# Moving the latents' input projection, the prompt's ranking and the grouping of the latent tiles in a two-layer trunk kernel

**Profiler page.** How to read it: one execution, slowest core, us unless ns; L and a number is a source line. 1 busy time by engine, 2 the same in 40 slices (tenths; PEclk the granted TensorE clock), 3 DMA queues, 4 the chain that set the end, 5 groups by cost and what they waited for, 6 DMA issues and landing times.

```text
span 4149.6 us, 32638 instructions
## 1 busy us (share of the span) xinstructions
PE 2942.8 (71%) x9247; PEld 1520.7 (37%) x9247; DVE 3047.3 (73%) x6149; ACT 1414.3 (34%) x4109; POOL 1613.3 (39%) x1309
## 2 busy tenths in 40 slices
PE   6699756875877844757768877776787677755665
PEld 2365342444522311423446323344355533222222
DVE  1406779978897847697778886978797898666666
ACT  1213323522233312235522332542464233332222
POOL 0001332434544524344333553434544454444443
PEclk8798887987999966877879988888998899888888
DMA  9143897989998999899999999999999999999998
GB/s 363 57 169 144 330 397 271 344 338 357 416 393 368 396 404 382 329 396 404 366 381 403 406 382 390 385 386 419 411 408 410 419 407 381 422 422 414 418 422 365
DMA packets 222322, 1521.91 MB, mean 367 GB/s; under 512 B 29757, under 2 KB 33537, under 8 KB 48822
## 3 DMA queue, kind: packets, MB, share of 16 engines
q0 software_dynamic: 186912, 1366.06, 81.3%
q1 hardware_dynamic: 35230, 153.77, 9.4%
HBM read 1516.49 MB, written 3.24 MB: 366 GB/s over the span
## 4 chain that ended last, share of the span: by engine, by line
DMA 29%; PE 29%; DVE 24%; issue 8%; POOL 4%; ACT 4%; DVEq 1%; SPq 1%; PEldq 0%; PEld 0%; ACTq 0%
DMA core_ring<-in_l_uv,core_experts 24%; PE sum_rows L1985 7%; DVE core_ring L1945 7%; DVE core_yv L1960 5%; POOL core_ring L1928 4%; PE sum_rows L2262 2%; PE j_in_ps L490 2%; PE s1c_query_pq L1699 1%; PE s1b_in_ps L490 1%; DMA s0a_h_w<-in_l_peer_wq 1%; DMA layer_slot<-in_l_uv,core_experts 1%; PE j_query_pq L1699 1%; DMA mod_w<-in_l_w_mod 1%; PE s0b_out_po L629 1%; DVEq L159 1%
## 5 line engine op out<-in xcount | busy, mean ns | idle before, releaser
L1928 POOL DMA_INDIRECT core_ring<-in_l_uv,core_experts x1209 | 1515.2, 1253 | 2111.3 <-PE sum_rows L1985 974.9
L1985 PE MATMUL sum_rows<-core_ring,core_diag 128*128 128x512 f32 x2820 | 1533.8, 689 | 600.6 <-ACT core_diag L1974 477.1
L1945 DVE CUSTOM_DVE_ANT_0 core_ring<-core_ring,core_hc 128x1024 f32<-128x1024 f32 x1209 | 1465.0, 1223 | 583.0 <-DMA core_ring<-in_l_uv,core_experts 408.3
L1985 PEld LDWEIGHTS sum_rows<-core_ring,core_diag 128*128 128x128 f32 x2820 | 576.1, 217 | 1482.6 <-ACT core_diag L1974 792.2
L1968 ACT ACTIVATE core_wt<-core_wt 128x1 f32<-128x1 f32 x1280 | 256.3, 200 | 1660.0 <-DVE core_wt L1945 1566.8
L1960 DVE SCALAR_TENSOR_TENSOR core_yv<-core_ring,core_wt,core_yv 128x1024 f32<-128x1024 f32 x494 | 632.7, 1281 | 22.6 <-ACT core_wt L1971 22.1
L1971 ACT ACTIVATE core_wt<-core_wt,core_gates 128x1 f32<-128x1 f32 x1280 | 376.8, 294 | 41.6
L1974 ACT ACTIVATE core_diag<-core_ident,core_wt 128x128 f32<-128x128 f32 x705 | 283.1, 401 | 23.0
L1985 PE MATMUL sum_rows<-layer_slot,layer_diag 128*128 128x512 f32 x184 | 107.6, 715 | 44.8 <-ACT layer_diag L1974 34.0
L2262 PE MATMUL sum_rows<-core_ring 128*128 128x416 f32 x320 | 117.8, 528 | 5.2 <-DVEq L159 4.1
L1945 DVE CUSTOM_DVE_ANT_0 layer_slot<-layer_slot,core_hc 128x1024 f32<-128x1024 f32 x71 | 86.9, 1224 | 44.0 <-DMA layer_slot<-in_l_uv,core_experts 29.8
(11 more groups left out here) (778 smaller groups left out, 3293.4 us busy)
## 6 DMA issues: line engine op xcount, KB each, us to landing
mod_w<-in_l_w_mod SPq DMA_DIRECT2D x16, 2048.0 KB, 12.5
core_ring<-in_l_uv,core_experts POOLq DMA_INDIRECT x1209, 11.9
core_ring<-in_l_w_mod POOLq DMA_DIRECT2D x6, 2048.0 KB, 11.0
s_mix_pr<-in_l_w_in SPq DMA_DIRECT2D x5, 1664.0 KB, 11.0
core_ring<-in_l_w_in POOLq DMA_DIRECT2D x5, 1664.0 KB, 10.5
p_h_w<-in_l_peer_wq SPq DMA_DIRECT2D x16, 512.0 KB, 4.5
s0a_h_w<-in_l_peer_wq SPq DMA_DIRECT2D x16, 512.0 KB, 12.9
s0b_h_w<-in_l_peer_wq SPq DMA_DIRECT2D x16, 512.0 KB, 8.0
```

The lines of the kernel that those rows point to most:

```text
L1928: nc.gpsimd.indirect_dma_start(self.slots[r], None, core.a[f"l{layer}_uv"], bass.IndirectOffsetOnAxis(ap=self.experts[:, t, n:n + 1], axis ...
L1945: nc.vector.tensor_tensor_reduce(self.slots[r][:, 0:D], self.slots[r][:, 0:D], self.hc[:], 1.0, 0.0, ALU.mult, ALU.add, self.wt[:, r:r + 1 ...
L1985: mm = nc.tensor.matmul(self.py[:, c * 512:(c + 1) * 512], self.diags[r], self.slots[r][:, D + c * 512:D + (c + 1) * 512], start=(at == 0) ...
```

**Timings so far.**

| what | value |
|---|---|
| time, median of 3 runs | 4137.85 us (4133.88 to 4142.95) |
| profiled execution: its own time, its span | 4151.75 us, 4149.6 us |
| busy share: TensorE, VectorE, ScalarE, GpSimd | 71%, 73%, 34%, 39% |
| moved by DMA in all | 1521.91 MB, mean 367 GB/s |
| of that the gathers' queue | 1366.06 MB, 81.3% of the 16 engines' span |
| mean DMA rate: 0 to 104, 104 to 208, 208 to 312 us | 363, 56, 170 GB/s |
| mean DMA rate: 376 to 480, 480 to 590, 590 to 690 us | 323, 369, 336 GB/s |
| prompt's ranking on VectorE, five operations of 16 rows each | 3.3 + 4.3 + 4.3 + 3.2 + 4.2 us |
| early latent projection, matmuls from 200 to 380 us | 288 of 320, 104.7 us |

**Reference program.**

```python
def peer(h, w_q, keys, u, v):                       # h: tokens x 1024
    qh = (x @ w_q).reshape(T, 8, 2, 128)
    s = jnp.einsum('thcd,hcnd->thcn', qh, keys)
    s1, i1 = lax.top_k(s[:, :, 0], 16)
    s2, i2 = lax.top_k(s[:, :, 1], 16)
    cand = (s1[..., :, None] + s2[..., None, :]).reshape(T, 8, 256)
    top_s, top_pos = lax.top_k(cand, 16)
    experts = jnp.take_along_axis(cidx, top_pos, axis=-1)
    gates = jax.nn.softmax(top_s, axis=-1)
    act = jax.nn.gelu(jnp.einsum('thkd,td->thk', u[experts], x))
    return jnp.einsum('thk,thkd->td', gates * act, v[experts])

for li in range(2):                                 # first for the prompt, then for the latents
    h = rms_norm(x, n1) * (1 + sc1) + sh1
    x = x + g1 * mixer[li](h)                       # li 0: h @ w_in (1024 x 2080), GLA || pooling, @ w_out
    x = x + g2 * peer(rms_norm(x, n2) * (1 + sc2) + sh2, w_q, keys, u, v)
```

**Modification.** The latents' norm and projection leave `Early` and become a stage of their own (`s0`) behind the prompt's selection. The prompt's scores are taken row by row in the query stage, and ranked there by VectorE. The other three latents of layer 0 are split into one (`s0b`) and two (`s0c`), each with its output projection, queries and selection. In the attention stages, the copies of the transposed probabilities from PSUM go from VectorE to ScalarE. Rates are set anew.

```diff
@@ program
-            ahead = Ahead(core, latents)
-            first_experts(core, "p0", 0, 0, EARLY_RATES, ahead)
+            first_experts(core, "p0", 0, 0, EARLY_RATES, ranked=True)
             early.finish()
             core.fill = bg
             bg.allow(1)
+            ahead = Ahead(core, latents)
...
+            layer0_rows(core, "s0", latents, pr, None, (), FIRST_RATES, ahead.load)
             la, st = m.sb("la", [P, LATENT_TILES, 2 * QK]), m.sb("st", [P, 2, LATENT_TILES, 2, DV])
             latent_decay_stage(core, "s0_decay", latents, pr, la, st, ahead, FIRST_RATES["decay"])
             layer0_mix(core, "s0a", latents, [0], pr, la, st, constants, (BAND_FIRST, BAND_AFTER), FIRST_RATES)
-            first_experts(core, "s0a", first, 0, FIRST_RATES, None, 2, env["h"][:, others[0], :])
+            first_experts(core, "s0a", first, 0, FIRST_RATES, 2, env["h"][:, others[0], :])
             bg.allow(2)
-            layer0_mix(core, "s0b", latents, [1, 2, 3], pr, la, st, constants, (BAND_AFTER, BAND_BEFORE), REST_RATES)
-        other_experts(core, "s0b", latents[1:], 0, 1, REST_RATES)
+            layer0_mix(core, "s0b", latents, [1], pr, la, st, constants, (BAND_AFTER, BAND_BEFORE), SECOND_RATES)
+            first_experts(core, "s0b", latents[1], 0, SECOND_RATES, 2, env["h"][:, latents[2], :])
+            bg.allow(3)
+            layer0_mix(core, "s0c", latents, [2, 3], pr, la, st, constants, (BAND_AFTER, BAND_BEFORE), REST_RATES)
+        other_experts(core, "s0c", latents[2:], 0, 2, REST_RATES)
@@ rates
-FIRST_RATES = {"norm": (2.0, PE_4, 5), "decay": (2.0, PE_8, 0), "gla": (1.6, PE_6, 4), "pool": (2.0, PE_2, 4),
-               "out": (1.7, PE_0, 3), "query": (1.0, PE_0, 2), "select": (0.8, PE_8, 3)}
-REST_RATES = {"norm": (3.0, PE_4, 5), "gla": (2.0, PE_6, 4), "pool": (2.0, PE_2, 4), "out": (1.75, PE_0, 3), "query": (2.0, PE_0, 2),
-              "first select": (1.5, PE_8, 3), "select": (2.1, PE_8, 3)}
+FIRST_RATES = {"norm": (2.0, PE_4, 5), "in": (1.9, PE_0, 4), "decay": (2.0, PE_8, 0), "gla": (1.6, PE_6, 4), "pool": (2.0, PE_2, 4),
+               "out": (1.7, PE_0, 3), "query": (1.0, PE_0, 2), "select": (1.1, PE_8, 3)}
+SECOND_RATES = {"gla": (2.0, PE_6, 4), "pool": (2.0, PE_2, 4), "out": (1.9, PE_0, 3), "query": (1.15, PE_0, 2), "select": (1.8, PE_8, 3)}
+REST_RATES = {"gla": (2.0, PE_6, 4), "pool": (2.0, PE_2, 4), "out": (1.9, PE_0, 3), "query": (1.25, PE_0, 2),
+              "first select": (2.0, PE_8, 3), "select": (2.1, PE_8, 3)}
@@ Early.load (GpSimd's queue)
-            pool.wait_ge(self.mod_mm, chunks)
-            pool.dma_start(self.scale, broadcast_row(mods[c, D:2 * D])).then_inc(self.rows_in, 16)
-            pool.dma_start(self.shift, broadcast_row(mods[c, 0:D])).then_inc(self.rows_in, 16)
-            for n in range(5):
-                if n >= 2:
-                    pool.wait_ge(self.mm_done, (n - 1) * len(self.tiles))
-                pool.dma_start(self.w[n % 2], a["l0_w_in"][n]).then_inc(self.w_in[n % 2], 16)
...
-            pool.wait_ge(self.out_done, 5 * len(self.tiles))
+            for i in range(len(self.rows)):
+                pool.wait_ge(self.stored[i], 16)
@@ query_stage, TensorE (with ranking)
+            def score(n):
+                if n == 0:
+                    pe.wait_ge(keys_in, 32)
+                pe.wait_ge(qT_done, n + 1)
+                nc.tensor.matmul(ranking.scores[:, n, :], qT[:, n, 0:P], keys[:, n * NKEYS:(n + 1) * NKEYS], start=True, stop=True
+                                 ).then_inc(ranking.scored, 1)
...
+                if n and ranking:
+                    score(n - 1)
@@ query_stage, VectorE (with ranking)
+            def rank(first):
+                rows = range(first, first + ROWS_AT_ONCE)
+                dve.wait_ge(ranking.scored, first + ROWS_AT_ONCE)
+                for j in rows:
+                    x = nc.vector.max(ranking.vals[:, j, 0:8], ranking.scores[:, j, :])
+                order(x)
...
+                if ranking and n >= ROWS_AT_ONCE + 1 and (n - 1) % ROWS_AT_ONCE == 0:
+                    rank(n - 1 - ROWS_AT_ONCE)
+            if ranking:
+                rank(HC - ROWS_AT_ONCE)
@@ select_stage (without the five ranking steps where ranking is given)
+    UNITS = 21 if ranking is None else 16
@@ attention_stage
         @block.scalar
...
+            def take_turned(n):
+                keys, _ = keys_of(which[n // QH])
+                act.wait_ge(tr_done, n + 1)
+                if n >= 2:
+                    act.wait_ge(o_mm, n - 1)
+                nc.scalar.activation(pT[:, n % 2, 0:len(keys), :], ptr[:, n % 2, 0:len(keys), :], ACT.Copy).then_inc(pT_done, 1)
...
                 if n % 2:
                     s.tick("scalar", act, n + 1)
+                    take_turned(n - 1)
+                    take_turned(n)
...
         @block.vector
-                nc.vector.tensor_copy(pT[:, n % 2, 0:len(keys), :], ptr[:, n % 2, 0:len(keys), :]).then_inc(pT_done, 1)
```

More of the change, by code:

```diff
@@ L590, in _ @@
                 if tag == "p0_out":
-                    env["early"].wait_rows(sp, 0, 1, 2)
+                    env["early"].wait_rows(sp, 0, 2, 3, 4)
                 for i, c in enumerate(conds):
@@ L877, in _ @@
             sp.dma_start(self.wsum_key, a["k_key_sums"]).then_inc(self.wz_in, 16)
-            early.wait_rows(sp, 2, 3)
+            early.wait_rows(sp, 0, 4, 5)
             sp.dma_start(core.bg.g2[:], broadcast_row(core.env["mods"][0, gate_at:gate_at + D])).then_inc(self.gate_in, 16)
@@ L1669, in _, with __init__, open_scores, query_stage @@
                     finish(n // QH - 1)
-                take_turned(n)
-                take_turned(n + 1)
             finish(len(which) - 1)
-def query_stage(core, tag, NT, hT, qT, queries, rate=None):
+LOW = -3.0e38
+ROWS_AT_ONCE = 4
+class Ranking:
+    def __init__(self, stage):
+        self.stage = stage
+        self.vals = stage.sb("vals", [P, 2 * PH, TOPK])
+        self.i1 = stage.sb("i1", [P, 2 * PH, TOPK], U32)
+        self.scored = stage.sem("scored")
+    def open_scores(self):
+        self.scores = self.stage.ps("scores", [P, 2 * PH, NKEYS])
+def query_stage(core, tag, NT, hT, qT, queries, ranking=None, keys=None, keys_in=None, rate=None):
     nc = core.nc
@@ L1682, in query_stage @@
         pq = s.ps("pq", [P, 2, 512])
-        q_mm, qT_done = s.sem("q_mm"), s.sem("qT_done")
+        left = None if ranking is None else s.sb("left", [P, ROWS_AT_ONCE, NKEYS])
+        q_mm, qT_done, dve_order = s.sem("q_mm"), s.sem("qT_done"), s.sem("dve_order")
         block = core.block
@@ L1700, in _ @@
                 mm.then_inc(q_mm, 1)
+                if n and ranking:
+                    score(n - 1)
                 s.tick("tensor", pe, n + 1)
+            if ranking:
+                score(HC - 1)
         @block.scalar
@@ L1711, in _ @@
         def _(dve):
+            order = Order(dve, dve_order)
+            def rank(first):
[4 more added lines that the diff above has]
+                order(x)
+                for j in rows:
+                    nc.vector.max_index(ranking.i1[:, j, 0:8], ranking.vals[:, j, 0:8], ranking.scores[:, j, :])
+                for j in rows:
+                    x = nc.vector.match_replace(left[:, j - first, :], ranking.vals[:, j, 0:8], ranking.scores[:, j, :], LOW)
+                order(x)
+                for j in rows:
+                    x = nc.vector.max(ranking.vals[:, j, 8:16], left[:, j - first, :])
+                order(x)
+                for j in rows:
+                    x = nc.vector.max_index(ranking.i1[:, j, 8:16], ranking.vals[:, j, 8:16], left[:, j - first, :])
+                order(x)
             for n in range(HC):
@@ L1715, in _, with select_stage @@
                 s.tick("vector", dve, n + 1)
-def select_stage(core, tag, tile, at, qT, keys, keys_in, experts, gates, rate=None):
+                if ranking and n >= ROWS_AT_ONCE + 1 and (n - 1) % ROWS_AT_ONCE == 0:
+                    rank(n - 1 - ROWS_AT_ONCE)
+            if ranking:
+                rank(HC - ROWS_AT_ONCE)
+def select_stage(core, tag, tile, at, qT, keys, keys_in, experts, gates, rate=None, ranking=None):
     nc = core.nc
@@ L1723, in select_stage @@
     iota, starts = keys[:, HC * NKEYS:HC * NKEYS + TOPK], keys[:, HC * NKEYS + TOPK:]
-    LOW = -3.0e38
-    with Stage(core, tag, 21, rate) as s:
+    UNITS = 21 if ranking is None else 16
+    with Stage(core, tag, UNITS, rate) as s:
         rest = s.sb("rest", [P, HC, NKEYS])
-        vals = s.sb("vals", [P, HC, TOPK])
-        i1 = s.sb("i1", [P, HC, TOPK], U32)
+        if ranking is None:
+            vals, i1 = s.sb("vals", [P, HC, TOPK]), s.sb("i1", [P, HC, TOPK], U32)
+            pscore = s.ps("pscore", [P, HC, NKEYS])
+        else:
+            vals, i1, pscore = ranking.vals, ranking.i1, ranking.scores
         idxf = s.sb("idxf", [P, HC, TOPK])
@@ L1746, in _ @@
             pe.wait_ge(keys_in, 32)
-            for n in range(HC):
```

(124 more changed lines are left out.)

73 lines of the change are left out of this document (1 added, 72 removed).

**Outcome.** Change in run time: +2.3%.

The changed kernel takes 4234.05 us (4229.26 to 4241.89), the kernel before beside it 4137.25 us: ratio 1.0228, 95% interval 1.021 to 1.0246, by that ratio some 94 us slower. The forecast was a faster kernel, and the time lies above the forecast range.

A forecast was written before the change was run, and what follows sets the result against it. The prediction took the stream of expert rows to bound the kernel from about 376 us on; -68 +52 +12 -37 -5 -4 = -50 us gave 4088 us, range 4015 to 4145.

The forecast's parts named there:

- The stream's begin: Ahead of the expert-row stream: with the early latent projection off this path, the stream starts near 305 us, -68 us.
- The new loads: Projection loads (8.5 MB) competing with the stream, plus second passes over query and output weights: some 21 MB, +52 us.
- The projection beside a partly fed stream: The moved projection's matmuls, some 115 us, run beside an only partly fed stream: +12 us.
- The dip of the three-tile mixing: 170 us at 302 GB/s in the three-tile latent mixing mostly fill to about 385 GB/s: -37 us.
- smaller ones: Smaller dips in the stream's rate, besides that of the three-tile latent mixing: -5 us.
- The copies: Attention copies (0.61 us each) leave VectorE for ScalarE; as the stream bounds there, only -4 us.
- The way to the other side: First latent's longer foreground exhausts the prompt's 128 gathers; stream stops some 60 us, dip only moves: about 4195 us; slower 0.14.

**Why the prediction was wrong.**

The main cause is the moved projection. It put 192 us of norm and matmuls between the prompt's selection and the first latent's, a stretch in which the stream of gathers may take 128 and no more, and it put all later selections off, up to layer 1's first one. With only the latents of layer 0 split into one, one and two, and the copies on ScalarE, the kernel took 4145.5 us (1.0012 of before); with the projection moved as well, and the ranking beside it, 4234.05 us (1.0228). So 0.0216, or 89 us, came with that move, at equal bytes (1537 and 1536 MB). Some of it is owed to the split: with the old grouping the move costs 0.014, or 58 us (1.0098 with it, 0.9958 with the copies alone).

The forecast began from the premise that from 376 us on the stream of expert rows sets the pace. In the changed kernel the foreground sets it, up to layer 1's first selection. By then all 640 gathers of layer 0 have been issued, with the move and without it, and the rest takes the same time: 1752 us of a span of 4239.9 us, against 1757 us of 4130.6 us in the profiled run with split and copies alone. So the date of that selection decides: 2488 us instead of 2373.5 us, because the stream began 73 us earlier and the foreground from its begin to that selection became 188 us longer. With all but an eighth of the projection's matmuls left out, and few gathers beside them, that selection came 70 us earlier than in the changed kernel, and the rest again took 1752 us.

Where the time went can be read from DMA rates too. Let the loss of a stretch be its length times (1 - rate/413), with the 413 GB/s that the kernel before reaches from 3200 to 4000 us. The changed kernel is set against the one with split and copies alone (profiled spans 4239.9 and 4130.6 us, which lie 109 us apart, the medians 89 us):

| stretch | split and copies alone | changed kernel | difference |
|---|---|---|---|
| to the stream's begin | 372 us at 170 GB/s: 219 | 299 us at 177: 171 | -48 |
| to the first latent's selection | 305 us at 347: 49 | 192 us at 362 and 309 us at 289: 116 | +68 |
| to the second modulation | 857 us at 383: 62 | 313 us at 369 and 564 us at 381: 77 | +15 |
| layer 1 to its first selection | 674 us at 388: 41 | 640 us at 342: 110 | +69 |

The sum, +104, is nearly all of the 109 us between the two profiled runs.

The Trainium skill's HBM Reference (Specifications (TRN2)) gives about 425 GB/s for a core that streams alone; the trace agrees, with 422 GB/s in its best slices.

Point by point:

- **The stream's begin: right.** Forecast 305 us, measured 298.9 us. Forecast -68 for it and about +21 for the projection's 8.5 MB, which now come later; the loss ahead of the stream fell by 48 us, as these two terms together say. One reading behind the forecast was too broad: the DMA engines were not nearly empty all the time ahead of 376 us, but moved 363 GB/s in the first 104 us; 37 GB/s held for the last 64 us only.
- **The new loads: right in size.** Forecast some 12.6 MB and 31 us; 14.2 MB more were moved, 34 us at 413 GB/s. The split nearly pays for them where the stream isn't short: with the split and the copies alone the stretch of the other latents' stages lost 62 us instead of 91, and the whole kernel took 1.0012 of the time before.
- **The projection beside a partly fed stream, put at +12: this step failed; it was +68.** I priced how fast the stream runs beside the matmuls and not how much it may take. In the 500.6 us between the two selections the changed kernel moved 192 us x 362 + 308.6 us x 289 GB/s = 159 MB, all 128 gathers and the weights among it, and 159 MB take 384 us at 413 GB/s. The other 116 us had to be idle, whatever the rates, as long as the foreground lasts 500.6 us. They lie beside the norm and projection (24 us) and in the first latent's stages (93 us), where a gather waits 51.0 us for the selection. Before, the same stretch was 309 us long and took 88 gathers; 40 were left for the next one. With 32 instead of 59 gathers placed beside the norm and projection the 51.0 us wait closed, these stages ran beside 223 instead of 362 GB/s, and the kernel took 4247.8 us.
- **The wait ahead of layer 1's first selection, not in the sum at all: +69.** From the stream's begin to layer 1's first selection the foreground lasts 2189 us instead of the 2001 us with split and copies alone, so the 640 gathers of layer 0 run out before it: a wait of 76.6 us, where the other kernel waits 1.9 us. With the projection's matmuls cut to one eighth and few gathers beside them, the two stages were 83 us shorter, layer 1's first selection came 70 us earlier, and the time fell by 0.0159, or 66 us: four fifths of what the foreground lost in length.
- **The dip of the three-tile mixing, put at -37, and smaller ones at -5: the direction was right, but the gain isn't kept.** With split and copies alone the loss there fell by 29 us; in the changed kernel, by 14. Alone the split, with its rates, costs 0.0031; beside the moved projection, where the stream has nothing in hand, it costs 0.013 (1.0228 with it, 1.0098 without it). Without it, a wait of 63.1 us stood at the three-tile group's first selection instead of the 76.6 us at layer 1's.
- **The copies, put at -4: -17 us in the kernel before.** Alone they gave 0.9958 (0.9945 to 0.9971). Beside the split they gave less, some 8 us (1.0012 with both, 1.0031 with the split alone); what they give in the changed kernel wasn't measured.
- **The way to the other side** that the prediction named, the prompt's 128 gathers exhausted and a stop of some 60 us, is what happened (51.0 us); at 4195 us it lacked the second stop of 76.6 us, and a chance of 0.14 was far too low for something that a division could decide.

The Trainium skill's Perfetto Trace Analysis (Optimization Strategy) advises to find the gaps on the most contended engine and the semaphore that ends each. The trace bears that out: the two gaps of 51.0 and 76.6 us in GpSimd's gathers, each ended by a selection, led to the cause, and the shares of busy time (VectorE 73% before and after) did not.

What stays open: the ranking under the queries was not run without the moved projection, so its own share of the 73 us that the stream began earlier isn't known, nor is that of the first latent's selection rate, which changed with it. Neither can be the larger part of the loss, since the kernel with the thinned projection keeps both and gains 66 us over the changed one. The projection was not tried at any other place behind the prompt's selection.

**What to carry to other kernels.**

A stream that needs permits (here 128 gathers for a selection) has a supply for each stretch between two permits: set the bytes that it may move there against the length of the foreground in that stretch, before asking how well the two overlap. Here a stretch of 309 us of foreground got 192 us more, while what the stream may move in it fills 384 us, so 116 us of it were idle. Then find the last permit at which everything allowed has been taken: the rest of the run starts there, so its date counts. Here the stream began 73 us earlier, but the foreground to that permit became 188 us longer. Where a pacing rate closes one wait, look where the idle time reappears before counting it as won.

**What the runs showed of the hardware.**

The copy of 128x512 from PSUM took 679 ns on VectorE and 582 ns on ScalarE, that of 128x384 548 and 475 ns (medians of the same stages before and after). ScalarE's copies were thus faster by 13 to 14%, and with them alone the kernel before became 0.42%, some 17 us, faster, where 4 us had been forecast; why the gain is larger wasn't tested.
